# One tile of memory reading ahead of the experts, and the sample's reading inside their last group

### Which function is being tuned?

```python
x = x + merge_groups(o_att, y, z, lp)                 # concat(norms) @ w_out  (2048 x 1024)
x = x + memory_attention(rmsnorm(x, lp['norm_mem_w']), mk, mv, lp)
x = x + peer_ffn(rmsnorm(x, lp['norm_ffn_w']), lp)
...
def memory_attention(xn, mk, mv, lp):                 # 4 heads of 256, 256 memory tokens
    q = (xn @ lp['w_mq']).reshape(b, t, MEM_HEADS, MEM_HEAD_DIM)
    s = jnp.einsum('bthd,bmhd->bhtm', q, mk) * (MEM_HEAD_DIM ** -0.5)
    o = jnp.einsum('bhtm,bmhd->bthd', softmax(s), mv)
    return o.reshape(b, t, D_MODEL) @ lp['w_mo']
...
def peer_ffn(xn, lp):                                 # per token: 8 heads x top 16 = 128 experts of 16384
    q = (xf @ lp['peer_wq'])                          # routing: q against 2 x 128 keys per head, top 16
    act = gelu(einsum('ted,td->te', lp['peer_u'][ib], xb))
    return einsum('te,ted->td', gb * act, lp['peer_v'][ib])
```

### What does the change do?

`memory_read` handles tile 0 alone (`READ = 1`), and `memory_read_sample` is gone. In `expert_mix` the groups are {0}, {1,2}, {3,4}, {5,6} and {7, sample}: all but the first are read inside the turns. Group 1's reading is squeezed to 61 turns for 112 steps, from turn -19 on; the others keep one step for each turn. In the last group the sample's 8 rows stand in the place of a second tile for the projections, and new code (`read_own`) reads the cached keys and values through the same chunks (16 each); its `w_mo` product waits for that, 37 turns later than in other groups. The loops that called `read` for one group in a turn now call it for each `(g, r)` in `reads[turn]`. The diff, cut:

```diff
-    GROUPS = TILES // GT
+    GROUPS = 5
...
-    READ_AT = {1: 0, 2: 120, 3: 248}
-    ROUTE_AT = {0: -17, 1: 111, 2: 231, 3: 359, 4: 424}
+    READ_AT = {2: 50, 3: 162, 4: 273}
+    PLACE_AT = {0: -21, 1: 43, 2: 158, 3: 269, 4: 419}
+    ROUTE_AT = {0: -17, 1: 47, 2: 167, 3: 295, 4: 423}
     FIRST = ROUTE_AT[0] - 4
-    OUT_AT, ASK_AT, BACK_AT = 9, 48, 82
+    OUT_AT, ASK_AT, KEYS_AT, VALUES_AT = 9, 48, 84, 106
...
+    def tile_at(group, a):
+        return 2 * group - 1 + a if group else 0
+    def rows_of(tile):
+        return P if tile < TILES else DEC
+    def back_of(group):
+        return 82 if group < GROUPS - 1 else 119
+    def turn_of(group, r):
+        return -19 + (r + 6) * 61 // 112 if group == 1 else READ_AT[group] + r
+    def value_step(i):
+        return VALUES_AT + 5 * i // 8
+    reads = {}
+    for g in range(1, GROUPS):
+        for r in range(-6, back_of(g) + 26):
+            reads.setdefault(turn_of(g, r), []).append((g, r))
...
+            if g == GROUPS - 1:
+                steps += [(KEYS_AT + i, "key", i) for i in range(2 * DEC)]
+                steps += [(value_step(i), "value", i) for i in range(2 * DEC)]
...
+            def read_own(m, r):                        # VectorE's part; TensorE and ScalarE have theirs
...
+                if KEYS_AT <= r < KEYS_AT + 2 * DEC:
+                    i = r - KEYS_AT
+                    b, k = i // 2, i % 2
+                    n = chunk_of["key", i]
+                    dve.wait_ge(own_wide_ready, b + 1)
+                    dve.wait_ge(chunk_in[n % CHUNKS], 16 * (n // CHUNKS + 1))
+                    for h in range(MEM_HEADS):
+                        cols = slice(h * MEM_HD, (h + 1) * MEM_HD)
+                        ins = nc.vector.tensor_tensor_reduce(chunk[:, n % CHUNKS, cols], chunk[:, n % CHUNKS, cols], wide[:, b % 2, cols], 1.0, 0.0,
+                                                             ALU.mult, ALU.add, own_scores[:, k, b, h:h + 1])
+                    ins.then_inc(own_keys, 1)
...
-                g, r = read_at(turn)
-                if g is not None:
+                for g, r in reads.get(turn, ()):
                     read(g, r)
...
-    READ = 2
+    READ = 1
...
-            memory_read(nc, io, psum, shared, w_out, w_mq, w_mo, mkT, mv, mixed, w_out_in, rows_in, own_in)
-            memory_read_sample(nc, io, psum, shared, w_out, w_mq, w_mo, x1, mixed[0:DEC, :], own_in)
+            memory_read(nc, io, psum, shared, w_out, w_mq, w_mo, mkT, mv, mixed, w_out_in, rows_in)
         expert_mix(nc, io, psum, shared, mkT, mv)
```

More of the change, by code:

```diff
@@ L1600, in _, with memory_kv_and_sample_step @@
                 nc.vector.tensor_copy(y[:, h * BANK:(h + 1) * BANK], psum[4 + h][:]).then_inc(state_copied, 1)
-def memory_kv_and_sample_step(nc, io, psum, shared, mkT, mv, w_out, w_mo, own_x, mixed_rows, w_out_in, rows_in, own_in):
+def memory_kv_and_sample_step(nc, io, psum, shared, mkT, mv, w_out, w_mo, mixed_rows, w_out_in, rows_in):
     ident, gain = shared["ident"], shared["gain_mem"]
@@ L1782, in _, with memory_read @@
             dve.drain()
-def memory_read(nc, io, psum, shared, w_out, w_mq, w_mo, mkT, mv, mixed, w_out_in, rows_in, own_in):
+def memory_read(nc, io, psum, shared, w_out, w_mq, w_mo, mkT, mv, mixed, w_out_in, rows_in):
     ident = shared["ident"]
-    READ = 2
+    READ = 1
     with Stage(nc) as stage:
@@ new lines, in group_of, with place_of, columns_of, parts_of @@
+    def group_of(tile):
+        return (tile + 1) // 2
+    def place_of(tile):
+        return (tile + 1) % 2 if tile else 0
+    def rows_of(tile):
+        return P if tile < TILES else DEC
+    def columns_of(group):
+        return (tiles_of(group) - 1) * P + rows_of(tile_at(group, tiles_of(group) - 1))
+    def back_of(group):
+        return 82 if group < GROUPS - 1 else 119
+    def turn_of(group, r):
+        return -19 + (r + 6) * 61 // 112 if group == 1 else READ_AT[group] + r
+    def parts_of(group):
+        return ((0, 0), (0, 1), (1, 0), (1, 1)) if group < GROUPS - 1 else ((0, 0), (1, 0))
@@ L2396, in first_use @@
         return sorted(uses)
     uses = first_use()
-    chunk_of = {key: n for n, (_, _, key) in enumerate(uses)}
+    chunk_of = {key: n for n, (_, _, _, key) in enumerate(uses)}
     def loads_at(turn):
@@ L2415, in turned_at @@
         for g, at in ROUTE_AT.items():
-            a = turn - back - (at - 4)
+            a = turn - back - PLACE_AT[g]
             if 0 <= a < tiles_of(g):
-                return g * GT + a
+                return tile_at(g, a)
         return None
-    def read_at(turn):
-        for g, at in READ_AT.items():
-            if -8 <= turn - at < 112:
-                return g, turn - at
-        return None, None
-    def tiles_of(group):
-        return GT if group < GROUPS else 1
     with Stage(nc) as stage:
@@ L2472, in expert_mix @@
         own_sum = x1[0:DEC, 1, :]
-        x_in, res_in = [sem(f"ex_x_in{i}") for i in range(3)], sem("ex_res_in")
+        own_columns = rows[:, 0, 0:512].rearrange("p (m c b) -> p m c b", m=2, c=DEC * MEM_HEADS)
+        own_scores = rows[:, 0, 512:512 + 2 * DEC * MEM_HEADS].rearrange("p (m b h) -> p m b h", m=2, b=DEC)
+        own_p = rows[0:DEC * MEM_HEADS, 0, 576:576 + N_MEM]
+        own_o = rows[0:DEC, 1, :]
+        own_peak, own_total = sb("own_peak", [DEC * MEM_HEADS, 1]), sb("own_total", [DEC * MEM_HEADS, 1])
+        x_in, res_in = sem("ex_x_in"), sem("ex_res_in")
         turned, xT_ready = sem("ex_turned"), sem("ex_xT_ready")
@@ L2485, in expert_mix @@
         idxf_ready, own_turned, idxT_ready = sem("ex_idxf_ready"), sem("ex_own_turned"), sem("ex_idxT_ready")
-        wide_in, own_res_in, gain_own_in = [sem(f"ex_wide_in{b}") for b in range(DEC)], sem("ex_own_res_in"), sem("ex_gain_own_in")
+        wide_in, gain_own_in = [sem(f"ex_wide_in{b}") for b in range(DEC)], sem("ex_gain_own_in")
+        own_scale_ready, own_scale_full, own_q_ready, own_spread, own_wide_ready = (
+            sem("own_" + n) for n in ("scale_ready", "scale_full", "q_ready", "spread", "wide_ready"))
+        own_keys, own_values, own_scored, own_peak_ready, own_p_exp, own_p_ready, own_p_turned, own_columns_ready = (
+            sem("own_" + n) for n in ("keys", "values", "scored", "peak_ready", "p_exp", "p_ready", "p_turned", "columns_ready"))
+        own_o_ready, own_o_turned, own_oT_ready, own_xn_stored = (sem("own_" + n) for n in ("o_ready", "o_turned", "oT_ready", "xn_stored"))
         own_dotted, own_gelu, own_ready, own_mixed = (sem("ex_" + n) for n in ("own_dotted", "own_gelu", "own_ready", "own_mixed"))
@@ L2530, in load_keys @@
                 sp.dma_start(keys[:, k % 2, :], io["route_keys"][i * P:(i + 1) * P, :]).then_inc(keys_in[k % 2], 16)
-            def load_x(tile, i):
-                sp.dma_start(x_rows[:, tile % 3, :], io["xn"][tile * P:(tile + 1) * P, :]).then_inc(x_in[i], 16)
             def quarters(name, tile):
@@ L2541, in load_res @@
                     sp.wait_ge(stored, 32 * tile)
-                if tile >= GT:
-                    sp.wait_ge(x2_stored, 32 * (tile // GT))
+                if tile:
+                    sp.wait_ge(x2_stored, min(32 * group_of(tile), 16 * (TILES - 1)))
                 for c in range(2):
@@ L2554, in load_mixed @@
                 m, a, c = g - 1, j % 2, j // 2
-                tile = g * GT + a
+                tile = tile_at(g, a)
+                n = rows_of(tile)
                 if c:
@@ L2560, in load_mixed @@
                     sp.wait_ge(ms2_ready, 2 * m)
-                sp.dma_start(rows[:, a, :], io["mixed"][tile * P:(tile + 1) * P, c * D:(c + 1) * D]).then_inc(mixed_in[a], 16)
+                sp.dma_start(rows[0:n, a, :], io["mixed"][tile * P:tile * P + n, c * D:(c + 1) * D]).then_inc(mixed_in[a], 16)
             def load_x1(g):
@@ L2568, in load_x1 @@
                 for a in range(GT):
-                    tile = g * GT + a
-                    sp.dma_start(x1[:, a, :], io["x_prompt"][tile * P:(tile + 1) * P, :]).then_inc(x1_in, 16)
+                    tile = tile_at(g, a)
+                    src = io["x_prompt"][tile * P:(tile + 1) * P, :] if tile < TILES else io["x_sample"]
+                    sp.dma_start(x1[0:rows_of(tile), a, :], src).then_inc(x1_in, 16)
             def store_x2(g, a):
-                tile = g * GT + a
+                tile = tile_at(g, a)
                 sp.wait_ge(x2_ready, GT * (g - 1) + a + 1)
@@ L2596, in _ @@
                     head = head_at(turn, back)
-                    if head is not None and 2 * head + i < (GROUPS + 1) * LOOKS:
+                    if head is not None and 2 * head + i < GROUPS * LOOKS:
                         load_keys(2 * head + i)
-                g, r = read_at(turn)
-                if r == -6:
-                    load_mixed(g, 0)
-                    load_mixed(g, 1)
-                if r in (3, 4):
-                    load_mixed(g, r - 1)
-                if r == 10:
-                    load_x1(g)
```

(189 more changed lines are left out.)

363 lines of the change are left out of this document (88 added, 275 removed).

### Where does the old version spend its time?

How to read it: one execution, slowest core, us unless ns; L and a number is a source line. 1 busy time by engine, 2 the same in 40 slices (tenths; PEclk the granted TensorE clock), 3 DMA queues, 4 the chain that set the end, 5 groups by cost and what they waited for, 6 DMA issues and landing times.

```text
span 4419.2 us, 50109 instructions
## 1 busy us (share of the span) xinstructions
PE 3316.3 (75%) x15685; PEld 1502.2 (34%) x15685; DVE 2496.7 (56%) x5492; ACT 1252.6 (28%) x3882; POOL 1387.7 (31%) x1240
## 2 busy tenths in 40 slices
PE   8997889997888687776687776668777666666655
PEld 4555245553442433321233321233332122222211
DVE  2333256555212767554677754676755467766664
ACT  2333133331001233242222342232233223223231
POOL 0000033330000343343433443433344444334442
PEclk9997899997988899898899988789998888878787
DMA  6001000005413899999999999999999999999996
GB/s 212 29 28 45 27 15 14 19 14 197 188 38 143 346 417 417 420 420 414 419 401 411 418 411 414 419 393 417 411 420 409 414 419 397 412 415 401 419 413 284
DMA packets 229582, 1316.88 MB, mean 298 GB/s; under 512 B 27488, under 2 KB 43781, under 8 KB 95664
## 3 DMA queue, kind: packets, MB, share of 16 engines
q0 software_dynamic: 148608, 1082.20, 59.4%
q1 hardware_dynamic: 79592, 231.89, 14.0%
q10 hardware_dynamic: 1152, 0.00, 0.0%
HBM read 1283.48 MB, written 32.68 MB: 298 GB/s over the span
## 4 chain that ended last, share of the span: by engine, by line
DMA 42%; DVE 11%; PE 5%; issue 4%; ACT 3%; DVEq 1%; ACTq 1%; POOL 0%; POOLq 0%
DMA ex_ring<-in_expert_uv,ex_idx 41%; DVE ex_ring L3131 6%; PE psum L2744 4%; ACT ex_diag L2926 1%; ACT ex_weight L2921 1%; PE psum L2721 1%; ACT ex_dots L2917 0%; DMA ex_ring<-in_expert_uv,ex_idxT 0%; ACTq L2922 0%; DVE ex_best_at L3057 0%; POOL ex_ring L2663 0%; DVE ex_match L3084 0%; DVE ex_top_at L3026 0%; DVE ex_match L3092 0%; DVE ex_match L3059 0%
## 5 line engine op out<-in xcount | busy, mean ns | idle before, releaser
L2744 PE MATMUL psum<-ex_ring,ex_diag 64*64 64x512 f32 x8192 | 1244.1, 732 | 855.0 <-ACT ex_diag L2926 827.2
L3131 DVE CUSTOM_DVE_ANT_0 ex_ring<-ex_ring,ex_x_rows 128x1024 f32<-128x1024 f32 x1024 | 1252.4, 1225 | 922.2 <-DMA ex_ring<-in_expert_uv,ex_idx 816.5
L2663 POOL DMA_INDIRECT ex_ring<-in_expert_uv,ex_idx x1024 | 1173.2, 1146 | 1731.2 <-PE psum L2744 1492.9
L2744 PEld LDWEIGHTS psum<-ex_ring,ex_diag 64*64 64x64 f32 x8192 | 302.1, 152 | 1552.4 <-ACT ex_diag L2926 1139.4
L2917 ACT ACTIVATE ex_dots<-ex_dots 128x2 f32<-128x2 f32 x512 | 104.1, 203 | 1936.4 <-DVEq L3134 1935.7
L2721 PE MATMUL psum<-ex_xT,ex_chunk 128*128 128x256 f32 (+1 forms) x1280 | 310.9, 390 | 4.2 <-ACT ex_sub L2902 2.9
L2926 ACT ACTIVATE ex_diag<-ex_unit,ex_weight 128x64 f32<-128x64 f32 x1024 | 300.5, 340 | 36.9 <-issue 2.1
L1122 PE MATMUL psum<-w_zx,ssd_hT 128*128 128x512 f32 (+1 forms) x768 | 295.1, 541 | 7.5 <-DMA ssd_hT<-scratch_hT 6.7
L2721 PEld LDWEIGHTS psum<-ex_xT,ex_chunk 128*128 128x128 f32 x1280 | 231.6, 205 | 179.9 <-issue 156.0
L2921 ACT ACTIVATE ex_weight<-ex_gates,ex_dots 128x1 f32<-128x1 f32 x1024 | 245.6, 286 | 36.2 <-issue 1.1
L320 PE MATMUL psum<-w_qkv,att_hT 128*128 128x512 f32 x384 | 188.0, 637 | 11.1 <-DMA w_qkv<-in_w_in 4.4
(11 more groups left out here) (454 smaller groups left out, 3723.9 us busy)
## 6 DMA issues: line engine op xcount, KB each, us to landing
ex_chunk<-in_route_wq SPq DMA_DIRECT2D x80, 512.0 KB
ex_chunk<-in_w_out SPq DMA_DIRECT2D x48, 512.0 KB
ex_ring<-in_expert_uv,ex_idx POOLq DMA_INDIRECT x1024, 22.8
ex_chunk<-in_read_wq SPq DMA_DIRECT2D x24, 512.0 KB
ex_chunk<-in_w_mo SPq DMA_DIRECT2D x24, 512.0 KB
w_zx<-in_w_in SPq DMA_DIRECT2D x1, 10304.0 KB, 34.2
w_out<-in_w_out SPq DMA_DIRECT2D x2, 4096.0 KB
w_out<-in_cache_mem_k SPq DMA_DIRECT2D x8, 1024.0 KB, 11.3
```

Source lines behind the costliest of these rows:

```text
L2663: nc.gpsimd.indirect_dma_start(out=ring[:, n % RING, :], out_offset=None, in_=io["expert_uv"], in_offset=bass.IndirectOffsetOnAxis(ap=idx[ ...
L2744: ins = nc.tensor.matmul(psum[r][c * HP:(c + 1) * HP, :], diag[half, q % 3, s, :], ring[half, n % RING, D + c * BANK:D + (c + 1) * BANK], ...
L3131: nc.vector.tensor_tensor_reduce(ring[:, n % RING, 0:D], ring[:, n % RING, 0:D], x_rows[:, tile % 3, :], 1.0, 0.0, ALU.mult, ALU.add, dots ...
```

### How long did it take before?

| what | before |
|---|---|
| time, median of 3 runs | 4419.82 us |
| the profiled execution's own time / its span | 4421.29 / 4419.2 us |
| TensorE busy / VectorE busy | 3316.3 us (75%) / 2496.7 us (56%) |
| chain that ended last: DMA `ex_ring<-in_expert_uv` | 41% of the span |
| bytes of the gathers (queue 0) / of all DMA | 1082.20 / 1316.88 MB |
| first gather issued | 1471.92 us |

### Faster or slower?

The kernel now needs 2.8% less time.

The changed kernel takes 4299.23 us (median of 4 runs, 4295.21 to 4301.85), against 4419.24 us for the kernel before in the same comparison: ratio 0.9723, 95% interval 0.9711 to 0.9736. The span of the profiled execution is 4300.0 us against 4419.2, 119.2 us less.

What follows compares the result with a forecast made beforehand. The expert stage was taken as bound by DMA at 418 GB/s, the two stages ahead by TensorE and latency. 4420 - 214 + 83 + 36 = 4325 us, between 4290 and 4360.

Steps and rivals of the forecast that it cites:

- What is removed: Ahead of the experts, on the path: tile 1's attention 71 us, the sample's stage 143 us, together 214 us.
- What is added: Expert stage: fourth weight pass 16.8 MB, sample's keys and values 16.8, tile 1's rows about 1; 83 us at 418 GB/s.
- The squeeze of group 1: Tile 0's turns: 380 us TensorE work against 395 us transfers overlap imperfectly; 36 us for later first gather and starved turns.
- The later first gather: Ahead of the first routing scores: transposes for group 1 stand before them and delay the first gather; part of the 36 us.
- The way to slower: Late chunks and rows make tile 0's turns 3 us longer each: 190 us more, about 4515 us; slower had chance 0.06.

### Why was the prediction right, and which term was too large?

The main cause of the 119 us is that two stages ahead of the experts, which held the path while the transfer engines were mostly idle (busy for 0.09 and 0.34 of the time), went away, and what they did came back as bytes in a stage that is bound by bytes. The experts' first instruction came 212.3 us sooner (1441.44 to 1229.18 us), and the stretch from the first gather to the last mixing, the gather stretch below, carried 33.1 MB more (1198.40 to 1231.47 MB) at nearly the same rate (413 and 412 GB/s), 80 us. The forecast of 4325 us was 26 us too long, nearly all of it in one term, the price of squeezing a group's reading.

- **What is removed, forecast at 214 us: right, 212.3 us measured.** The forecast read it from the timeline as distances between first instructions (tile 1's own attention, and the sample's stage from its first transposes to the experts'), not as busy time, so the waits inside the stages were counted. In a kernel whose loads of the sample's keys and values were cut to 16 of 1024 columns, putting back the sample's stage took the time from 4265.45 to 4405.94 us, 140.5 us, against the 143 us read from the trace.
- **What is added, forecast at 83 us for 34.6 MB: right, 80 us for 33.1 MB.** With the loads of the sample's keys and values cut to 16 columns and all instructions kept, the gather stretch shortened by 40.0 us; the 16.6 MB that were missing are 40.3 us at its rate. So in that stage the bytes of the sample's reading have a price and its instructions on TensorE and VectorE have none that shows. The Trainium skill's page "DMA: Bandwidth & Descriptors", section "Issuing engines are not separate DMA queues", says that transfers started by different engines run and interleave on the same 16 DMA engines. The traces agree: the loads that were cut are started by SyncE, the gathers by GpSimd, and the stretch of the gathers shortened by the bytes of the loads.
- **The squeeze of group 1 (the reading of tiles 1 and 2 pressed into 61 turns of the experts' loop, most of them tile 0's), forecast at 36 us: this term was mis-sized; it measured 10 to 14 us**, 7.1 for the later first gather, 3 for first turns below the full rate, and 4 at most that lie later and need not be its doing. The forecast compared 380 us of TensorE work with 395 us of transfers and held that two nearly full resources would not overlap perfectly. They nearly did: between 1350 and 1500 us TensorE was busy for 133 of 150 us and the transfers ran at 416 to 418 GB/s. The one stop that cost a little came first. Eleven gathers of 1 MiB may be outstanding, and GpSimd stood still for 29.6 us behind a full ring (1280 to 1310 us); the transfers kept their rate for 20 of these and then fell for 20 us (window, us, busy PE, PEld, DVE, ACT, POOL, granted clock, DMA share, GB/s):

```profile
1287.00:1300.00 13.00, 11.14 (x27) 4.51 (x25) 8.79 (x24) 4.09 (x12) 0.00 (x0) 1.00 1.02 415
1300.00:1310.00 10.00, 6.44 (x29) 2.90 (x29) 8.89 (x21) 1.27 (x5) 0.02 (x1) 0.83 0.93 368
1310.00:1320.00 10.00, 10.00 (x47) 5.01 (x48) 3.96 (x9) 2.60 (x11) 4.53 (x4) 1.00 0.93 360
```

  Begun nine turns later and squeezed to 52 turns, the reading cost next to no transfer time (416 to 418 GB/s from 1300 us on) and the median was 8 us lower, 4290.79 us. The limit came when the reading began with the first turn and was squeezed to 42 turns: the rate fell to 353 to 380 GB/s for 200 us, and the gather stretch grew by 25.7 us.
- **The later first gather is a matter of order.** The forecast named it: transposes for group 1 stand before the first routing scores. The lead, from the experts' first transposes to the first gather, grew from 30.5 to 37.6 us although tile 0 alone has half the routing work. The chain of waits after shows TensorE held by rows for group 1 in that lead (start us, us, what):

```profile
1232.71 11.34 DMA pair_p<-scratch_mixed
1244.09 1.12 PE psum L2564 x4
1245.21 1.42 PE psum L2533 x8
...
1247.53 4.67 DMA pair_p<-scratch_mixed
```

  With the reading begun nine turns later the lead was 25.9 us, and begun with the first turn 22.1 us.
- **The way to slower did not occur.** It needed tile 0's turns to become 3 us longer each because TensorE was held up by late chunks. Of the products in the reading, w_out's waited 4.3 us and w_mo's 1.4 us for chunks in all four passes; the routing's waited 4.5 us, all of it in one wait before 1303.56 us.

The two halves of the change are not equal. With tile 1 moved and the sample's stage still in its place (its second reading in the last group carried no bytes to speak of), the gain was 0.42%, some 17 us. That agrees with 71 us saved, less some 40 for the bytes of the fourth pass and 10 to 14 for the squeeze. The sample's stage was the larger part: about 142 us removed against 40 us of bytes.

### What carries over to other kernels?

Work that sits in a latency-bound stage with idle transfer engines is worth moving into a transfer-bound stage: its price there is its bytes at the sustained rate, and its instructions cost nothing as long as the engine that frees the ring's buffers still does so in time for the next transfers. Price the stage that goes away as the distance between the first instructions of its neighbours, and price what comes back as megabytes over the stretch's measured rate. When work is squeezed ahead of a pipeline's start, look at what it puts in front of the first transfer in each engine's own order; begin it later, as long as the transfer rate in the windows doesn't fall.

### What was not expected of the hardware?

TensorE at 85 to 91% busy, in order and with waits of its own, did not lower the transfer rate (416 to 418 GB/s between 1350 and 1500 us), not even where it was busy without a break for 40 us (columns as above, GB/s last):

```profile
1380.00:1400.00 20.00, 20.00 (x117) 13.59 (x118) 15.99 (x46) 6.20 (x26) 10.68 (x8) 1.00 1.02 414
1400.00:1420.00 20.00, 20.00 (x131) 12.89 (x133) 9.13 (x19) 5.37 (x23) 6.57 (x6) 1.00 1.02 418
```

A ring of 11 MiB is 28 us of transfers at 418 GB/s (11 x 1.05 MB), and the longest stop of the gathers' issuing engine, 29.6 us, was a little longer: the rate fell to 360 to 368 GB/s for 20 us. Before the gathers began, 512 KiB chunk loads from SyncE landed in 3.5 us (routing weights, median of four) and 7.2 us (w_out, median of four), and among the gathers in 8.5 and 9.0 us; with four chunks TensorE waited some 11 us for them in the whole stage. Code that the change doesn't touch ran up to 10 us longer or shorter up to the same instruction (1167.42 to 1177.30 us in five kernels), as much as some of the effects looked for here.
